# Hybrid Fourier and retention block on one core: remainders of y on one engine, a term kept in PSUM, loads and first tiles reordered

**Trace summary.** One profiled execution on the slowest core, in us unless ns is written; L12 is line 12 of the kernel. 1 busy time (PEld: TensorE's weight loads), 2 busy tenths in 40 slices (PEclk: granted clock), 3 DMA queues, 4 the chain that ended last, 5 costly groups with the idle time before them and its releaser, 6 DMA issues.

```text
span 1340.9 us, 16536 instructions
## 1 busy us (share of the span) xinstructions
PE 1304.5 (97%) x6236; PEld 1063.1 (79%) x6236; DVE 811.9 (61%) x1263; ACT 560.7 (42%) x939; POOL 202.2 (15%) x108
## 2 busy tenths in 40 slices
PE   4999999999999999999999999999999999999997
PEld 1778788888888888887788878888888788888886
DVE  4573577752663434447568765665564479768866
ACT  5862121241121112113467754555454454554444
POOL 1115330111432222217450000000000000000000
PEclk8999999999999999999999999999999999999999
DMA  9314220201254344438433354444437986368534
GB/s 384 138 32 136 85 95 1 64 28 49 67 177 134 126 126 141 126 115 309 163 136 118 126 173 147 160 158 141 151 125 252 391 297 189 114 192 270 194 105 162
DMA packets 88471, 204.35 MB, mean 152 GB/s; under 512 B 11700, under 2 KB 11956, under 8 KB 87368
## 3 DMA queue, kind: packets, MB, share of 16 engines
q1 hardware_dynamic: 75552, 170.18, 37.7%
q10 hardware_dynamic: 11048, 26.82, 6.3%
q0 software_dynamic: 1792, 6.29, 1.4%
HBM read 159.72 MB, written 43.53 MB: 152 GB/s over the span
## 4 chain that ended last, share of the span: by engine, by line
PE 91%; DVE 4%; DMA 2%; issue 1%; ACT 1%; SPq 0%; POOL 0%; ACTq 0%; DVEq 0%
PE ps L2146 20%; PE ps L2148 20%; PE ps L2147 19%; PE ps L2610 7%; PE ps L2618 7%; PE ps L2613 7%; PE ps L2636 2%; PE ps L2209 2%; DMA ada_in<-in_w_ada 1%; PE ps L2329 1%; DMA b<-in_w_stream 1%; PE ps L2189 1%; PE ps L2311 1%; PE ps L2270 1%; PE ps L2182 1%
## 5 line engine op out<-in xcount | busy, mean ns | idle before, releaser
L774 POOL TENSOR_TENSOR ring_lo<-raw,ring_hi 128x1024 fp32r<-128x1024 f32 x58 | 141.5, 2446 | 468.4 <-ACT ring_hi L861 468.3
L2146 PE MATMUL ps<-t_hi,s_hi 128*128 128x512 f32 x392 | 153.4, 391 | 1.6 <-DVE t_lo L2036 1.6
L2147 PE MATMUL ps<-t_lo,s_hi 128*128 128x512 f32 x392 | 153.0, 390 | 0.0
L2148 PE MATMUL ps<-t_hi,s_lo 128*128 128x512 f32 x392 | 153.0, 390 | 0.0
L2146 PE MATMUL ps<-hT_hi,ring_hi 128*128 128x512 f32 x320 | 125.0, 391 | 0.0
L2147 PE MATMUL ps<-hT_lo,ring_hi 128*128 128x512 f32 x320 | 124.5, 389 | 0.0
L2148 PE MATMUL ps<-hT_hi,ring_lo 128*128 128x512 f32 x320 | 124.5, 389 | 0.0
L1270 ACT ACTIVATE s_hi<-s_raw 128x512 fp32r<-128x512 f32 x112 | 70.6, 631 | 121.5 <-DMA b<-in_w_stream 63.5
L861 ACT ACTIVATE ring_hi<-raw 128x1024 fp32r<-128x1024 f32 x62 | 64.9, 1057 | 111.7 <-PE ps L2148 54.9
L2032 DVE TENSOR_TENSOR s_lo<-s_raw,s_hi 128x512 fp32r<-128x512 f32 x112 | 77.2, 690 | 53.8 <-ACT s_hi L1270 52.8
L1749 DVE SCALAR_TENSOR_TENSOR ada_acc<-ada_raw,silu_c,ada_acc 128x1024 f32<-128x1024 f32 x28 | 44.7, 1595 | 96.5 <-DMA ada_raw<-in_w_ada 96.1
(11 more groups left out here) (401 smaller groups left out, 2832.5 us busy)
## 6 DMA issues: line engine op xcount, KB each, us to landing
s_raw<-ff_scr SPq DMA_DIRECT2D x112, 256.0 KB, 2.8
raw<-in_w_stream SPq DMA_DIRECT2D x50, 512.0 KB, 3.5
ada_raw<-in_w_ada ACTq DMA_DIRECT2D x32, 512.0 KB, 4.2
ff_scr<-ffs SPq DMA_DIRECT2D x16, 1024.0 KB, 4.8
t_raw<-in_w_stream SPq DMA_DIRECT2D x64, 256.0 KB, 3.3
w_B_raw<-in_w_stream SPq DMA_DIRECT2D x48, 256.0 KB, 2.8
ff_scr<-ffa SPq DMA_DIRECT2D x16, 768.0 KB, 4.5
b<-in_w_stream SPq DMA_DIRECT2D x48, 256.0 KB, 4.9
```

What stands on the lines that cost most here:

```text
L774: nc.gpsimd.tensor_tensor(lo_ap, raw_of(i), hi_ap.bitcast(F32), ALU.subtract).then_inc(split, 1)
L2146: M(dst, lhsT=l_hi, rhs=r_hi, start=first, stop=False, skip_group_check=goes_on)
L2147: M(dst, lhsT=l_hi, rhs=r_lo, start=False, stop=False, skip_group_check=goes_on)
L2148: return M(dst, lhsT=l_lo, rhs=r_hi, start=False, stop=last, skip_group_check=goes_on)
```

**Timings so far.**

- median of 3 runs: 1342.12 us (1342.08 to 1343.88)
- the profiled execution's own time: 1342.68 us
- its span: 1340.9 us
- TensorE busy: 1304.5 us, 97%
- VectorE, ScalarE, GpSimd busy: 811.9, 560.7, 202.2 us
- TensorE idle, wait that ended it: `ada_in` load: 13.8 us in 7 waits
- the same: no wait seen (first k projection): 4.3 us
- the same: VectorE `gated`: 2.2 us in 2 waits
- the same: ScalarE `x_b` (a transpose of x): 0.8 us
- matmul of 128x512, mean of one: 391 ns

**Reference program.**

```python
mod_x = silu(c) @ w_ada + b_ada                    # sh1, sc1, g1, sh2, sc2, g2
h_x = rms_norm(x, norm1_gain) * (1 + sc1) + sh1    # and the same for 256 context tokens
u, q, k, v, g, ga, gb = split(h_x @ w_in)          # q, k are rotated by a position table
y = sigmoid(ga) * (fourier_mix(u) @ four_w_out) + sigmoid(gb) * ((silu(g) * o_n) @ ret_w_out)
x = x + g1 * (y @ w_out)
h2 = rms_norm(x, norm2_gain) * (1 + sc2) + sh2
x = x + g2 * (square(relu(h2 @ w_mlp1)) @ w_mlp2)
return rms_norm(x, final_gain)
```

**Change tried.**

- The scale `1 + sc1` times the gain: `gain * (1 + b)` is made early; the row in PSUM is multiplied by the gain in place, and the two are added, so each op of the late chain reads PSUM. The shift is made apart.
- Rotation: the product with the sine overwrites the PSUM bank; the subtraction and the addition read it there. The bank is given back after the fourth op instead of the second, and that signal replaces `roped`.
- First tile: ScalarE normalises context tile 1 first, then modulates and rounds the first tile in two halves. TensorE does hi*hi, then lo*hi, then hi*lo for tile 0.
- y's remainders 0 to 6: GpSimd made 0, 1, 2, 4, 6 and VectorE 3, 5; now VectorE makes all. TensorE waits for tile 7's rounded part alone before its first pass over it.
- Third pair of the MLP: the copies and the sum of product "22" move ahead of other work.
- Down projection: the loads of g2b, b2b and the final gain move from step 8 to step 33, those of x2 (four of 1 MB) from steps 9, 11, 13, 15 to 12, 15, 50, 54.

```diff
-                if s == 8:
+                if s == 2 * FP + 1:
                     sp.wait_ge(row_stored, 16 * 8)
...
-                if s in (9, 11, 13, 15):
-                    n = (s - 9) // 2
-                    if s == 9:
+                if s in (12, 15, 3 * FP + 2, 3 * FP + 6):
+                    n = (12, 15, 3 * FP + 2, 3 * FP + 6).index(s)
+                    if n == 0:
...
-            for i in range(INDEX[("cs", 2)], INDEX[("wo", 4)]):
-                lo(i)
-            for t in (0, 1, 2, 4, 6):
-
-                pool.wait_ge(y_hi_done, t + 1)
-                nc.gpsimd.tensor_tensor(yT_lo[:, t, :], y_in[:, t, :], yT_hi[:, t, :].bitcast(F32),
-                                        ALU.subtract).then_inc(y_split, 1)
-            for i in range(INDEX[("wo", 4)], len(STREAM)):
+            for i in range(INDEX[("cs", 2)], len(STREAM)):
                 lo(i)
...
+            def first_tile():
+
+                hi_ap, _, _ = h_tile(TILES[0])
+                hv = h_f[:].rearrange("p (c t) -> p c t", c=KT)
+                act.wait_ge(side_done, SIDX[("x", 0, 1)] + 1)
+                act.wait_ge(mod_ready, 3)
+                for half in range(2):
+                    for c in (4 + 2 * half, 5 + 2 * half):
+                        q = c - 4
+                        ins_ = A(h_f[:, c * P:(c + 1) * P], ps[:, side_bank(("x", 0, 1)), q * P:(q + 1) * P], ACT.Identity,
+                                 scale=a1[:, c, 1:2], bias=mod[:, c, 1:2])
+                    if half:
+                        ins_.then_inc(side_free[SIDX[("x", 0, 1)] % 2], 1)
+                    side_out(act, ("x", 0, half))
+                    cs = slice(4 * half, 4 * half + 4)
+                    A(hi_ap[:, cs, :], hv[:, cs, :], ACT.Copy).then_inc(hhi_done, 1)
...
-            h_half(0)
-            h_his(0)
-            hi_to(("k", 2))
             norm(1)
+            first_tile()
             hi_to(("k", 3))
...
+                if j == 1:
+                    copy_up(6, j + 1)
                 if j + 2 < FP:
                     w_his(j + 2, LATER_UNITS[:2])
                 if j > 1:
                     relu_square("21", j)
-                if j == 1:
-                    copy_up(6, j + 1)
                 if j + 2 < FP:
                     w_his(j + 2, LATER_UNITS[2:4])
+                if j == 1:
+                    copy_up(7, j + 1)
...
+            rows = ps[:, 0, :].rearrange("p (c q z) -> p q c z", c=4, q=4)[:, :, :, 0:2]
+            do(V.tensor_tensor(mod[:].rearrange("p (q c) r -> p q c r", q=2), rows[:, 0:2], by_half(bmod1[:, 0:KT]),
+                               ALU.add))
+            do.chain(V.tensor_tensor(rows[:, 2:4], rows[:, 2:4], by_half(gain1[:]), ALU.mult))
+            V.tensor_tensor(a1[:].rearrange("p (q c) r -> p q c r", q=2), rows[:, 2:4], by_half(gained_b[:]), ALU.add
+                            ).then_inc(mod_ready, 1)
...
+                do.chain(V.tensor_tensor(ta.rearrange("p (h f) -> p h f", f=HD // 2), flat, cos, ALU.mult))
+                do.chain(V.tensor_tensor(flat, flat, sin, ALU.mult))
+                do(V.tensor_tensor(dv[:, :, 0, :], av[:, :, 0, :], sv[:, :, 1, :], ALU.subtract))
+                do.chain(V.tensor_tensor(dv[:, :, 1, :], av[:, :, 1, :], sv[:, :, 0, :], ALU.add), main_free[i % 2],
+                         i // 2 + 1)
...
+                if m == KT - 1:
+                    y_remainder(0)
+                    y_remainder(1)
                 dve.wait_ge(gates_done, 2 * m + 2)
...
-                    for t in (3, 5):
-                        dve.wait_ge(y_hi_done, t + 1)
-                        V.tensor_tensor(yT_lo[:, t, :], y_in[:, t, :], yT_hi[:, t, :].bitcast(F32),
-                                        ALU.subtract).then_inc(y_odd_split, 1)
+                    for t in range(2, KT - 1):
+                        y_remainder(t)
...
-                ff_sums(j)
                 if j == 1:
                     add_up("22", j + 1)
+                ff_sums(j)
...
                         M(dst, lhsT=l_hi[:, kt, :], rhs=r_hi[:, cols_], start=kt == 0, stop=False)
-                        M(dst, lhsT=l_hi[:, kt, :], rhs=r_lo[:, cols_], start=False, stop=False)
+                        if s:
+                            M(dst, lhsT=l_hi[:, kt, :], rhs=r_lo[:, cols_], start=False, stop=False)
...
-                            pe.wait_ge(*((y_hi_done, kt + 1) if kt < KT - 1 else (y_odd_split, 3)))
+                            pe.wait_ge(*((y_hi_done, kt + 1) if kt < KT - 1 else (y_split, KT)))
```

More of the change, by code:

```diff
@@ L218, in program @@
         gain2 = small("gain2", [P, KT])
-        mod = small("mod", [P, 2 * KT, 2])
+        mod = small("mod", [P, KT, 2])
         a1 = small("a1", [P, KT, 2])
+        gained_b = small("gained_b", [P, KT])
         mod2 = small("mod2", [P, 2, KT])
@@ L259, in program @@
         sq = place("sq", o_t + 14336, [P, RW])
-        qb = place("qb", o_t + 16384, [P, RW])
         qa = place("qa", o_t + 18432, [P, RW])
@@ L350, in program @@
         decay_exp = sem("decay_exp")
-        roped = sem("roped")
         vcat_ready = sem("vcat_ready")
@@ L383, in program @@
         y_split = sem("y_split")
-        y_odd_split = sem("y_odd_split")
         ada_raw_in = sem("ada_raw_in")
@@ L899, in h_half @@
                 act.wait_ge(mod_ready, 3)
-                if n:
-                    act.wait_ge(h_ready, n + 1)
+                act.wait_ge(h_ready, n + 1)
                 for q in range(4):
@@ L910, in h_his @@
                 hv = h_f[:].rearrange("p (c t) -> p c t", c=KT)
[L911 to L917, removed]
                 for half in range(2):
@@ L1330, in _ @@
                 if not last:
-                    copy_up(7, j + 1)
+                    if j > 1:
+                        copy_up(7, j + 1)
                     relu_square("22", j + 1)
@@ L1445, in _ @@
                 mask(h)
+            dve.wait_ge(first_in, 16 * 3)
+            do.chain(V.scalar_tensor_tensor(gained_b[:], bmod1[:, KT:2 * KT], 1.0, gain1[:], ALU.add, ALU.mult))
             tokens_mean(0)
@@ L1476, in _, with by_half, rope_tile @@
             tokens_mean(1)
+            tokens_rstd(1)
             dve.wait_ge(modT_done, 1)
[L1478 to L1484, removed]
+            def by_half(x):
+                return x.rearrange("p (q c) -> p q c", q=2)[:, :, :, None].to_broadcast([P, 2, 4, 2])
+            rows = ps[:, 0, :].rearrange("p (c q z) -> p q c z", c=4, q=4)[:, :, :, 0:2]
[4 more added lines that the diff above has]
+                            ).then_inc(mod_ready, 1)
             dve.wait_ge(mod_ready, 3)
-            def rope_tile(src, t, dst, ta, tb, i):
+            def rope_tile(src, t, dst, ta, i):
                 sv = src.rearrange("p (h e f) -> p h e f", h=HEADS, e=2)
@@ L1491, in rope_tile @@
                 av = ta.rearrange("p (h e f) -> p h e f", h=HEADS, e=2)
-                bv = tb.rearrange("p (h e f) -> p h e f", h=HEADS, e=2)
                 cos = rope[:, t, 0, :][:, None, :].to_broadcast([P, 2 * HEADS, HD // 2])
                 sin = rope[:, t, 1, :][:, None, :].to_broadcast([P, 2 * HEADS, HD // 2])
+                flat = src.rearrange("p (h f) -> p h f", f=HD // 2)
                 dve.wait_ge(main_done, i + 1)
[L1496 to L1502, removed]
+                do.chain(V.tensor_tensor(ta.rearrange("p (h f) -> p h f", f=HD // 2), flat, cos, ALU.mult))
[3 more added lines that the diff above has]
+                         i // 2 + 1)
             for s in range(1, 12):
@@ L1508, in _ @@
                     h_half(s - 1)
-                if s < 10:
+                if 2 <= s < 10:
                     tokens_rstd(s)
@@ L1517, in _ @@
                     i = MIDX[("k", t)]
-                    rope_tile(ps[:, i % 2, :], t, kv[:, t, :], t1[:, 0, :], t1[:, 1, :], i)
+                    rope_tile(ps[:, i % 2, :], t, kv[:, t, :], t1[:, 0, :], i)
             def v_decayed(dst, src, r, d):
@@ L1591, in _ @@
                         dve.wait_ge(side_done, SIDX[("qt", t - 1)] + 1)
-                    rope_tile(ps[:, MIDX[("q", t)] % 2, :], t, qa[:], qa[:], qb[:], MIDX[("q", t)])
+                    rope_tile(ps[:, MIDX[("q", t)] % 2, :], t, qa[:], qa[:], MIDX[("q", t)])
                 if j == 8:
@@ L1750, in add_row, with y_remainder @@
                                                     ALU.mult, ALU.add), ada_acc_done)
+            def y_remainder(t):
+                dve.wait_ge(y_hi_done, t + 1)
+                V.tensor_tensor(yT_lo[:, t, :], y_in[:, t, :], yT_hi[:, t, :].bitcast(F32),
+                                ALU.subtract).then_inc(y_split, 1)
             for m in range(KT):
@@ L1770, in _ @@
                     add_row(m, 3)
-                    for t in (3, 5):
-                        dve.wait_ge(y_hi_done, t + 1)
-                        V.tensor_tensor(yT_lo[:, t, :], y_in[:, t, :], yT_hi[:, t, :].bitcast(F32),
-                                        ALU.subtract).then_inc(y_odd_split, 1)
```

(30 more changed lines are left out.)

**Effect.** Change in run time: -0.23%.

The changed kernel takes 1339.26 us (median of 20 runs, 1336.40 to 1342.05) where the kernel before takes 1342.10 us (median of 20, 1340.09 to 1344.62): 2.8 us less by the medians, and a ratio of 0.9977 (95% interval 0.9971 to 0.9983). The profiled executions have spans of 1338.0 and 1340.9 us, 2.9 us apart, so the two traces may be compared at the size of the result, though single executions of one kernel differ by up to 5.7 us.

A forecast was written before the change was run, and what follows sets the result against it. TensorE was taken to bound the kernel, busy 1304.5 of 1340.9 us. Savings of 2.7 + 0.7 + 1.3 + 1.6 + 1.6 = 7.9 us, kept as 7, gave 1335.1 us, range 1332.3 to 1338.8.

The forecast's parts named there:

- the merge: Ahead of the output projection: y's remainders on VectorE alone, 1.2 us each, end TensorE's wait, saving 1.3 us.
- The feared way to a slower kernel: GpSimd's weight remainders stretch VectorE's five late ones to 3.3 us each; last tile 8 us late, 1343.5 us; chance slower 0.03.
- The rotation: VectorE's 2.6 us two-SBUF op beside GpSimd led to TensorE's 0.8 us transpose wait; most should go, 0.7 us.
- I put the start at 2.7 us: Before the first projection matmul TensorE stands 4.3 us; shorter scale op and earlier, later-wanted weight remainders save 2.7 us.
- The third pair's sum moves ahead of four adds (2.4 us), which covers its 1.6 us wait.: Third pair of the MLP: the earlier sum removes TensorE's wait, 1.6 us saved.
- Spreading 4 MB of loads should end the 1.6 us wait in the down projection.: Down projection: spreading the loads removes TensorE's wait, 1.6 us saved.
- small waits usually come back somewhere: Allowance over the whole kernel: the summed saving of 7.9 us was cut to 7.

**Why the prediction was wrong.**

It forecast 1335.1 us with a range of 1332.3 to 1338.8; the kernel takes 1339.26 us. The direction was right, the gain 2.8 us instead of 7. TensorE does bound the kernel, and it is busy 1303.7 us after and 1304.5 before, so its idle time was nearly all that was at stake, as said.

The main cause of the measured gain is the merge, that is, the last tile of y ahead of the output projection. With y's remainders split between GpSimd and VectorE again and TensorE waiting for the last tile's remainder again, and all else changed, TensorE waits 1.34 us for the last tile once more and the kernel takes 1340.14 us: 0.9 us more by the medians, 1.2 by the ratios (0.9986 and 0.9977), of a gain of 2.8. The forecast of 1.3 us for it was right. Its reason, that VectorE alone is faster without GpSimd beside it, is only one of two: the kernel before had the last tile's rounded part ready 2.0 us before TensorE came to it and made TensorE wait for the remainder, so the new wait alone would by that trace have done the same. The feared way to a slower kernel, GpSimd's weight remainders falling on VectorE's late ones, did not come about: they stretched two of VectorE's later ops to 3.4 and 2.8 us, too late to matter.

The rotation was put at 0.7 us and gave 0.55: the op that took 2.6 us beside GpSimd takes 0.4 with one operand in PSUM, the wait of 0.8 us is gone, and the later release of the PSUM bank cost nothing. That an op of VectorE with two operands in SBUF and an op of GpSimd that reads SBUF hold each other up, and one with a PSUM operand does not, is also what the Trainium skill says (SBUF — State Buffer, "Who interferes with whom"); the scale op's fall from 1.79 to 0.17 us beside a GpSimd op agrees.

The steps that failed:

- "I put the start at 2.7 us": a shorter scale op (1.4 us of it), ScalarE going on by halves, and GpSimd's weight remainders starting 0.5 us sooner and wanted a pass later. In the profiled executions the second tile starts 0.09 us sooner and, counted from the transposes of the scale rows, 0.6 us later; GpSimd's remainders start 0.6 us later. The step saw the scale op shorten and missed that the change also puts it behind the second context tile's reciprocal root mean square, which hangs on a load: that tile landed at 29.9 us, and the scale was ready 3.2 us after the transposes began, where 1.2 us is possible. Nor did it count TensorE's clock, though it said that each matmul keeps its cost: half clock lay over the first tile's work until 41 us. With 16 unused matmuls to keep TensorE busy ahead of it the clock stayed up; by the traces half clock cost 1.6 us in that execution of the changed kernel and 0.4 us in two others with the same start, and the median fell by 0.4 us, to 1338.83 us. Taking the other gains as the traces show them (0.55 + 1.33 + 0.26 + 0.44 = 2.6 us) leaves about 0.3 us of the median for the start; that is a remainder, not a measurement.
- "The third pair's sum moves ahead of four adds (2.4 us), which covers its 1.6 us wait." It did, with the 0.4 us beside it, and 1.8 us of waits stand in the fourth pair: net 0.26 us instead of 1.6. TensorE, no longer held in the third pair, came to the fourth sooner, and the weight loads wanted there stand in the queue behind a 1 MB store of the second pair's sums: they took 5.9 to 6.9 us to land, where the same three took 3.2 to 5.5 us in the kernel before. With three loads of 256 KB ahead of that store both waits are gone from the trace.
- "Spreading 4 MB of loads should end the 1.6 us wait in the down projection." It did. The same part of the change moved 1.5 MB of gate loads and a 1.2 us add to just ahead of the four steps in which VectorE has 4.2 us of work per 2.7 us of TensorE; VectorE waited 4.3 us for an operand there, and TensorE 1.15 us later. Net 0.44 us. With those loads and the add back in their old place neither wait is there.

One run keeps the account of the start open. With VectorE and ScalarE put back to their old order at the start, and TensorE's order and all else left as changed, the kernel took 1342.45 us, as slow as the kernel before: 3.2 us lost, more than the whole gain. Its trace shows that the scale was ready 2.0 us sooner, counted from the row transposes, and that TensorE waited 2.6 us for the second context tile instead; the second tile started 1.05 us later (0.9 of it because the rows were ready later), and 1.5 us more of waits at the output projection came from VectorE's adds falling beside GpSimd. What the start as a whole is worth against that of the kernel before, no run measures.

With the two sets of loads mended and TensorE kept busy at the start the kernel takes 1334.87 us, ratio 0.9945. That it is so near to what was forecast for the change alone is luck, since the added matmuls are no part of the change; but it shows that the gains put on the third pair and on the down projection were there to be had, and that the change gave most of them back at the next deadline. The allowance that "small waits usually come back somewhere" took 0.9 us off the sum where 5 us were due.

**What to carry to other kernels.**

A removed wait counts only once the engine's next deadline has been looked at: follow the moved work one stage on, and ask what stands behind it in the same queue, above all a large store ahead of small loads that are wanted soon. When an op moves ahead in an engine's order, list what the ops around it wait for, since a fast op behind a slow landing is no faster. Look at which signal an engine waits for before speeding up what makes it: here TensorE waited for a remainder when the rounded part was all it needed first. An op of VectorE with two SBUF operands beside a busy GpSimd is worth a PSUM operand or an idle GpSimd: here 0.17 for 1.79 us, 0.41 for 2.61, 1.2 for 3.3.

**What the runs showed of the hardware.**

- One kernel's start runs at half clock for different times: with the same start up to the edit, the clock came back at 41.0, 37.7, 38.1 and 38.3 us in four traces, and in the two traces in which TensorE was kept busy it stayed at 1.00 from 30 us on. Counted from the last scale op, this moved the second tile by 0.2 to 1.6 us, and it is part of the spread of single executions.
- Loads issued in the same order land at different times against each other: the second context tile was in use at 28.2 to 29.9 us, and the row transposes began at 28.8 to 31.9 us (the latest of them in a trace in which TensorE worked the eight matmuls ahead of the rows at half clock, 1.94 us instead of 1.06).
- An op with a single SBUF operand can be stretched beside GpSimd too: VectorE's rounding copy of 128x1024 took 2.77 us beside GpSimd's weight remainder and 0.69 us in the two traces in which GpSimd had ended before it.
